# Layer 1's query, key and value projected first, and eleven modulation units moved

## The edit

Layer 1's units are projected in the order queries, keys, values, then c and u by halves, then b: `IN_ORDER`. Its attention is cut into five steps (`attend`) that stand behind units 5, 6, 7 and 9 of that order and in the middle of the last unit. The convolution and its product with the gate are done by halves, the latter straight from PSUM (`conv`, `conv_gate`). The concatenation of layer 1 gets tiles of its own (`cat_own`) and four parts; its first out-projection unit multiplies chunks 4 to 7, 0 and 1 first and waits for the last part only before chunks 2 and 3. Rotated queries and keys lie in another tile.

Layer 0: modulation units 21, 22 and 23 leave the attention. Two stand behind the out-projection, one behind the transposes that follow (`GAP_MODS`). Layer 1: sections 0, 1, 3 and 4 (16 units) stay in layer 0's last arrays; section 2's four units stand at the layer boundary (three before the transposes, one behind them), section 5's four behind layer 1's out-projection (two and two), loaded on POOL's queue into buffers of their own (`late_raw`). The folds: section 2's after the fourth projection unit of layer 1; section 5's, in both layers, in expert array 3. Layer 0's cached keys are transposed after unit 2, and ACT copies them out one unit later. Two ring slots of layer 1, those of array 0, now wait until the late units are multiplied, since these lie in them.

```diff
+IN_ORDER = (list(range(12)), [6, 7, 8, 9, 2, 4, 3, 5, 0, 1])
-NEXT_GROUPS = [(s, q) for s in range(3) for q in ((0, 1), (2, 3))] + [(s, q) for s in range(3, 6) for q in ((0, 1), (2,), (3,))]
+NEXT_SECS = [0, 1, 3, 4]
+NEXT_GROUPS = [(s, q) for s in NEXT_SECS for q in ((0, 1), (2,), (3,))]
+EDGE_UNITS = [(2, q) for q in range(4)]
+LATE_UNITS = [(5, q) for q in range(4)]
+LATE_FOLD = 3
-ATT_MODS = [list(range(16, 24)), []]
+ATT_MODS = [list(range(16, 21)), []]
+GAP_MODS = [list(range(21, 24)), []]
...
+        late_raw = [whole(part(FEAT_AT, KC * TOK)), T(4096, 2, D), whole(raw_third), whole(pf[:, 0:2 * D])]
...
                 elif slot == RING - 1:
                     sp.wait_ge(cat_lo_done, cat_parts(l + 1))
                     sp.wait_ge(stored, 16 * (4 if l == 0 else 6))
+                    if l == 1:
+                        sp.wait_ge(next_mm, LATE_FROM + len(LATE_UNITS))
...
                     sp.wait_ge(slots_mm, (l - 1) * ARRAYS + RING_USERS[slot][-1] + 1)
+                    if slot == RING - 2:
+                        sp.wait_ge(next_mm, LATE_FROM + len(LATE_UNITS))
...
+                if l == 0:
+                    load_gap(0)
+                    load_gap(1)
                 load_shared(l)
+                if l == 0:
+                    load_gap(2)
...
                     pool.wait_ge(normed, 2 * G)
+                    pool.wait_ge(next_mm, LATE_FROM)
                     pool.dma_start(kc_in1, A["cache_att_k"][0, 0]).then_inc(cache_k_in, 16)
...
+                for i, (s, q) in enumerate(LATE_UNITS if l == 1 else []):
+                    pool.dma_start(late_raw[i], mod_source(1, s, q)).then_inc(late_loaded[i], 16)
                 keep_gate(l, 1)
```

ACT's order in layer 1, called before a unit's copy, and DVE's, called before and behind the split of the next unit:

```diff
+            def attention(at):
+                if at == 3:
+                    act.wait_ge(ms_ready, 1)
+                    nc.scalar.activation(small[:, 80:92], small[:, 92:104], ACT.Sqrt, scale=1.0 / P, bias=K("rms_eps")) \
+                        .then_inc(rms_ready, 1)
+                elif at == 5:
+                    qk_copy(0)
+                    qk_copy(1)
+                elif at == 6:
+                    qk_copy(2)
+                    qk_copy(3)
+                    act.wait_ge(cache_t, 2)
+                    nc.scalar.activation(kc_t1, ...).then_inc(cache_t_out, 1)
+                elif at in (7, 8):
+                    softmax_exp(1, at - 7)
+                elif at == 9:
+                    probs_copy(1, (6, 7, 0))
...
+                    if l == 1 and n == 3:
+                        rms_sums()
+                    elif l == 1 and n == 4:
+                        rms()
+                    elif l == 1 and n == 5:
+                        rope()
+                    elif l == 1 and n == 6:
+                        softmax_context(1, (6, 7, 0))
+                    elif l == 1 and n == 7:
+                        softmax_latent(1, (6, 7, 0))
+                    elif l == 1 and n == 8:
+                        normalise(sc_lat, 2 * P, 4)
+                    split_to(next_split(l, n))
...
+                    elif l > 0 and n == 2:
+                        edge_rows()
+                        link(V.memset(z_pad, 0.0))
+                    elif l > 0 and n in (6, 8):
+                        conv(n // 2 - 3)
+                    elif l > 0 and n == 7:
+                        normalise(sc_ctx, P, 3)
+                    elif l > 0 and n == 4:
+                        edge_section_out()
+                    elif l > 0 and n == 9:
+                        conv_gate(0)
```

TensorE's order:

```diff
+                if l == 1:
+                    edge_mods(range(3))
                 x_turned(l, 0)
+                if l == 1:
+                    edge_mods(range(3, 4))
...
+                    elif (l, n) == (1, 9):
+                        by_features(u, 4 + SPLIT_NO[u] % 2, lambda: attend(4))
...
+                    if l == 1 and n == 3:
+                        edge_fold()
+                    if l == 1 and n in (4, 5, 6, 8):
+                        attend((4, 5, 6, 8).index(n))
-                    if l == 0 and n == 1:
+                    if l == 0 and n == 2:
                         pe.wait_ge(cache_k_in, 16)
...
-                pe.wait_ge(cat_hi_done, cat_parts(l + 1))
-                pe.wait_ge(cat_lo_done, cat_parts(l + 1))
+                pe.wait_ge(cat_lo_done, cat_parts(l + 1) - l)

                 for n in range(OUT_UNITS):
                     by_tokens(out_unit(l, n), n, n == OUT_UNITS - 1)
-                    if n == 1 and l == 0:
-                        section_fold(5)
+                if l == 0:
+                    mods(GAP_MODS[0][:2])
+                else:
+                    late_mods(range(2))
                 x_turned(l, 1)
+                if l == 0:
+                    mods(GAP_MODS[0][2:])
+                else:
+                    late_mods(range(2, 4))
```

More of the change, by code:

```diff
@@ L1136, in softmax_in, with softmax_latent @@
                 V.tensor_tensor(sc_ctx, ctx, along(mx, P), ALU.subtract).then_inc(centred, 1)
+            def softmax_latent(l, banks):
+                own, cached = (ps[:, b, :].rearrange("p (h t) -> p h t", h=H) for b in banks[1:])
+                mx_own, mx_cached = small[:, 152:156], small[:, 156:160]
                 dve.wait_ge(scores, 2 * l + 2)
@@ L1568, in _ @@
                     section_out(4)
-                else:
-                    split_to(out_unit(l, 1))
-                for part in range(l, cat_parts(l + 1) - cat_parts(l)):
+                for part in range(cat_parts(l + 1) - cat_parts(l)):
+                    if l == 1 and part == 3:
+                        conv_gate(1)
                     cat_lo(l, part)
-                if l == 0:
-                    section_rows(5)
                 split_to(out_unit(l, 1))
@@ L1584, in _ @@
                 make_x(l, 1, 2, 3)
+                late_rows(l)
                 route(l)
@@ L1706, in by_tokens @@
                         pe.wait_ge(main_hi, SPLIT_NO[u] + 1)
[L1707 to L1708 removed]
                     out = ps[:, bank + 1, 0:UNIT] if last_out and g == 1 else ps[:, bank, g * UNIT:(g + 1) * UNIT]
[L1710 to L1713 removed]
+                    for ks in order:
+                        if ks == [2, 3] and g == 0:
+                            pe.wait_ge(cat_lo_done, cat_parts(2))
+                        hh = [(hi[:, k, c], w[0][:, k]) for k in ks] + [(lo[:, k, c], w[0][:, k]) for k in ks]
+                        hl = [(hi[:, k, c], w[1][:, k]) for k in ks]
+                        parts(out, hh, first=ks == order[0], last=False)
+                        if g == 0:
+                            pe.wait_ge(main_lo, SPLIT_NO[u] + 1)
+                        ins = parts(out, hl, first=False, last=ks == order[-1])
                     if last_out and g == 0:
```

360 lines of the change are left out of this document (221 added, 139 removed).

## The program it belongs to

```python
def adaln(cond, w_mod, b_mod):
    m = jax.nn.silu(cond) @ w_mod + b_mod
    return jnp.split(m, 6, axis=-1)

def odd_mixer_lat(h, w_in, w_out, conv_w, qn_g, kn_g, kc, vc):
    b_g, c_g, u, q, k, v = split(h @ w_in)          # 512, 512, 512, 512, 256, 256 wide
    conv = b_g * short_conv(c_g * u, conv_w)        # 3 taps along the tokens
    q, k = axial_rope(rms_norm(q, qn_g)), axial_rope(rms_norm(k, kn_g))
    att = attend(q, concat(k, kc), concat(v, vc))   # 4 heads, 2 key-value heads
    return concatenate([conv, att]) @ w_out

yp = post_norm(yp, op, mp[2], ln_g[l, 0], ln_b[l, 0])
yp = post_norm(yp, moe_ffn(modulate(yp, mp[3], mp[4]), *moe_w), mp[5], ln_g[l, 1], ln_b[l, 1])
```

## Where the time went without the edit

| | |
|---|---|
| median of 3 runs | 1160.86 us (1160.75 to 1165.44) |
| profiled execution | 1168.8 us, its span 1166.6 us |
| mean granted clock of TensorE | 0.965 |
| PE, DVE, ACT, POOL busy | 92%, 46%, 34%, 4% of the span |
| expert arrays of layer 0, of layer 1 | from about 209 us to 618 us, from about 767 us to 1148 us |
| moved by DMA | 303.23 MB, of which 256 loads of 512 KB for each of the three kinds of expert weights |

### Profiler output for the unedited kernel

One profiled execution on the slowest core, in us unless ns is written; L12 is line 12 of the kernel. 1 busy time (PEld: TensorE's weight loads), 2 busy tenths in 40 slices (PEclk: granted clock), 3 DMA queues, 4 the chain that ended last, 5 costly groups with the idle time before them and its releaser, 6 DMA issues.

```text
span 1166.6 us, 30686 instructions
## 1 busy us (share of the span) xinstructions
PE 1074.2 (92%) x12932; PEld 700.7 (60%) x12932; DVE 537.8 (46%) x1125; ACT 402.0 (34%) x768; POOL 51.9 (4%) x85
## 2 busy tenths in 40 slices
PE   4699998999999999999995987899999999999993
PEld 2589887555555555555544986765555555555541
DVE  0433556644444443334328485664434433444436
ACT  0463333233333333222225452423333333333331
POOL 1010010000000000110000101000000000000000
PEclk9799998999999999999997998899999999999997
DMA  9987785699999997455424763459999999600000
GB/s 332 328 294 248 272 311 197 234 409 408 408 408 408 407 407 288 175 213 188 166 81 152 195 234 110 190 203 396 408 408 408 408 408 408 241 2 3 2 2 36
DMA packets 106222, 303.23 MB, mean 260 GB/s; under 512 B 9148, under 2 KB 40156, under 8 KB 106088
## 3 DMA queue, kind: packets, MB, share of 16 engines
q1 hardware_dynamic: 94176, 262.17, 58.7%
q0 software_dynamic: 10576, 37.20, 9.1%
q10 hardware_dynamic: 1336, 1.92, 0.5%
HBM read 500.06 MB, written 2.52 MB: 431 GB/s over the span
## 4 chain that ended last, share of the span: by engine, by line
PE 85%; DVE 7%; DMA 3%; ACT 2%; SPq 2%; issue 1%; DVEq 0%; ACTq 0%
PE ps L1598 82%; PE ps L1601 3%; DMA slab<-in_w_mod 2%; SPq L615 2%; DMA temp<-in_cache_na_k 1%; DVE small L1265 1%; DVE slab L1083 1%; DVE temp L1263 1%; DVE temp L1260 1%; DVE x_lo L1343 0%; SPq L527 0%; DVE lo_main L1039 0%; ACT slab L947 0%; DVE x_tok L1291 0%; ACT temp L813 0%
## 5 line engine op out<-in xcount | busy, mean ns | idle before, releaser
L1598 PE MATMUL ps<-slab 128*32 128x256 f32 (+2 forms) x7792 | 542.6, 422 | 2.8 <-ACT ex L949 2.1
L1598 PEld LDWEIGHTS ps<-slab 128*32 128x32 f32 (+1 forms) x7792 | 259.5, 111 | 265.3 <-issue 141.9
L1474 DVE SCALAR_TENSOR_TENSOR o_lo<-ps,ex,o_hi 128x512 fp32r<-128x512 f32 x192 | 143.7, 750 | 174.3 <-ACT o_hi L953 169.7
L953 ACT ACTIVATE o_hi<-ps,ex 128x512 fp32r<-128x512 f32 x192 | 132.1, 688 | 205.3 <-PE ps L1598 194.6
L943 ACT ACTIVATE slab<-ps 128x128 f32<-128x128 f32 x96 | 26.7, 278 | 268.4 <-PE ps L1598 268.4
L1457 DVE TENSOR_TENSOR ex<-slab,ps 128x128 f32<-128x128 f32 x96 | 27.6, 288 | 190.1 <-ACT slab L943 190.1
L1039 DVE TENSOR_TENSOR lo_main<-slab,hi_main 128x2048 fp32r<-128x2048 f32 x30 | 68.7, 2290 | 89.7 <-ACT hi_main L771 89.6
L1598 PE MATMUL ps<-pick_at,x_hi 128*128 128x256 f32 x384 | 106.3, 309 | 0.8 <-DVE slab L1380 0.6
L1598 PEld LDWEIGHTS ps<-pick_at,x_hi 128*128 128x128 f32 x384 | 72.1, 188 | 39.6 <-issue 36.8
L1598 PE MATMUL ps<-pick_at,x_lo 128*128 128x256 f32 x384 | 95.5, 282 | 0.0
L1380 DVE COPY slab<-ps 128x512 f32<-128x512 f32 x96 | 66.3, 691 | 52.2 <-PE ps L1598 52.2
(11 more groups left out here) (236 smaller groups left out, 981.1 us busy)
## 6 DMA issues: line engine op xcount, KB each, us to landing
slab<-in_exp_w_gate SPq DMA_DIRECT2D x256, 512.0 KB
slab<-in_exp_w_up SPq DMA_DIRECT2D x256, 512.0 KB
slab<-in_exp_w_down SPq DMA_DIRECT2D x256, 512.0 KB
slab<-in_w_mod SPq DMA_DIRECT2D x24, 1024.0 KB, 11.9
slab<-in_w_in_even SPq DMA_DIRECT2D x12, 1024.0 KB, 11.2
slab<-in_w_in_odd SPq DMA_DIRECT2D x10, 1024.0 KB, 6.7
temp<-in_w_mod POOLq DMA_DIRECT2D x8, 1024.0 KB, 5.7
slab<-in_w_mod POOLq DMA_DIRECT2D x8, 1024.0 KB, 6.5
```

The costliest lines, as they stand in the source:

```text
L953: nc.scalar.activation(o_hi[:, c * 512:(c + 1) * 512], ps[:, 6 + c, :], ACT.Copy, scale=slot_gate[:, j % 2:j % 2 + 1]).then_inc(o_hi_out, 1)
L1474: V.scalar_tensor_tensor(out=o_lo[:, cols], in0=ps[:, 6 + c, :], scalar=slot_gate[:, j % 2:j % 2 + 1], in1=o_hi[:, cols].bitcast(F32), op0 ...
L1598: return nc.tensor.matmul(out, w, x, start=start, stop=stop)
```

## Measured

The edit saved 2.6% of the run time.

| | before | changed |
|---|---|---|
| median (lowest to highest) | 1161.14 us (1160.75 to 1165.44), 4 runs | 1131.12 us (1129.71 to 1132.48), 4 runs |
| profiled execution: own time, span | 1168.8, 1166.6 us | 1132.48, 1130.4 us |
| TensorE busy | 92% | 94% |

The ratio is 0.9738, 95% interval 0.9715 to 0.9761: 30.0 us faster, where 32.4 were forecast (1128.5). Run again in a later set, the changed kernel gave 1131.83 us beside 1162.94 for the kernel before (0.9723, 0.9699 to 0.9747).

The account below looks back on a forecast made before the run. TensorE, 92% busy, was taken as the bound. 3.0 + 2.5 + 1.1 + 8.0 + 16.6 - 1.0 + 2.2 = 32.4 us off 1168.8 gives 1136.4; less 7.9 to the median, 1128.5 us, range 1119 to 1139.

Parts of the forecast that it names:

- Cached keys, 3.0: Layer 0's projections: turning the cached keys one unit later avoids a wait and half clock; gain 3.0 us (1.5 to 4.0).
- Attention of layer 0, 2.5: Layer 0's attention without modulation units 21 to 23: gain 2.5 us (1.0 to 3.0), with about 1 us of new idle.
- Fold out of the out-projection, 1.1: Layer 0's out-projection: section 5's fold leaves it for expert array 3, gaining 1.1 us there.
- Norm of layer 0, 0 for its units: Norm behind layer 0's out-projection: units 21 to 23 fit into idle time, cost nothing; 1.0 us each if late.
- Boundary, 0: Layer boundary: section 2's units fit into TensorE's idle time and their transfers arrive in time; time change nothing.
- Layer 1's projections and attention, 16.6: Layer 1, first unit to out-projection: 69.8 us instead of 86.4, gain 16.6; 19 or 10 in other cases.
- Late transfers and fold, 0 and -1.0: Behind layer 1's out-projection: late units' transfers land in time and cost nothing; the late fold costs 1.0 us in the experts.
- Clock, 2.2: Both norms and the boundary: filled holes keep TensorE's clock up; 2.2 us taken, between 0 and 5.9, minus 1 possible.
- A: Rival, chance 0.13: DVE paces layer 1's projections, so their gain is 8 us and the time 1137 us.
- B: Rival, chance 0.10: late units' weights miss the end of layer 1's out-projection by 2 to 6 us; 1133 us.
- C: Rival, chance 0.10: the clock holds in every hole and layer 1's end is on time; 1122 us.
- D: Rival, chance 0.03: layer 1's first expert arrays start with an empty ring and transfers pace them; plus 44 us, 1172 us.

## Review

### Why the prediction was right, and where it was not

The mechanism and the place of the gain were as forecast; 1131.1 lies in the range, and 2.6 above the forecast. Two things that the prediction didn't have met in that number: terms read from one long execution that the typical one doesn't give back in full, and clock terms that came out near their sum by luck. By its own steps:

1. **Cached keys, 3.0: the step that failed.** The stretch itself came out as said (15.2 us in the kernel with this edit alone, 15.8 in the changed one), but that kernel is at 1.0002 of before. The 19.2 us that it was measured against belong to the execution of the earlier trace rows, whose wait of 1.78 and half clock two other profiles don't have (16.1 and 16.8), and what is left may go into unit 20's wait. In the changed kernel the term was not tested by itself. At 3.0 us it is larger than the whole miss of 2.6.
2. **Attention of layer 0, 2.5: right.** 27.38 to 24.92, and some 2.5 over the means of all profiles; against the second profile of before only 0.5 to 1.0 (25.94 to 24.92 or 25.40), since the removed wait varies by execution. The idle about 1 us came as said (1.05), but I left out that TensorE then may start the out-projection at half clock.
3. **Fold out of the out-projection, 1.1: mostly taken back there.** 24.55 to 24.72; the fold is gone, and half clock at the start costs 1.45 (24.72 against 23.27 at full clock, which two of seven profiles had).
4. **Norm of layer 0, 0 for its units: right.** Units 21 and 22 stand ahead of the transposes and unit 23 in the idle behind them, of which 1.57 us are left; TensorE waits for none of their transfers.
5. **Experts of layer 0, 8.0:** 7.9.
6. **Boundary, 0:** 0.0, and undoing it leaves it at 14.66.
7. **Layer 1's projections and attention, 16.6:** 15.7 in the first profile, 15.1 to 17.6 by pairing all four. TensorE's wait ahead of the out-projection was 1.30 (2.2 forecast), for the low part of the concatenation as laid out. No unit waited for its low part.
8. **Late transfers and fold, 0 and -1.0:** none waited for, and the experts of layer 1 are 1.0 longer. (4.2 and 2.9 MB at 343 GB/s are 20.7 us, not the 20.4 of the text; against its 21 us that changes nothing.)
9. **Clock, 2.2: near in the sum by luck, wrong in the places.** In stage lengths the norm of layer 0 gave 1.97 and layer 1's 1.83 (units put back where they were), 3.8 together; the boundary gave nothing, though 1.5 had been counted there. Against that stands the start at half clock under 3 (1.45 in five of seven profiles), for which I had counted at most 1, and at another place; and layer 1's first unit kept its half-clock start in half of the profiles. That all this ends near 2.2 was not foreseen.

Last, the step from the profiled execution to the median. 7.9 us were taken off and the terms kept whole, because they "carry over". Terms 1 and 2 hang on waits for transfers, and the 7.9 lie in the first five stages, with terms 1, 2 and a part of 9. Measured from the long first profile the gain is 36.2 us in span, from the second 28.3, and in the medians 30.0.

The signs named ahead came: layer 1's out-projection 70.7 us behind its first unit, the expert loops 7.9 shorter and 1.0 longer, layer 0's out-projection 2.8 us sooner against unit 4 (1.3 against the second profile of before). The rivals: A didn't come (TensorE has no wait between layer 1's first unit and the out-projection), B neither, C's clock held in two of three holes. D: with four late units ahead, the first arrays of layer 1 take what they took before (7.89 and 8.39 for the second and third, then 7.58), except where the moved fold stands (chain that ended last, third to fifth array, changed kernel):
```profile
756.47 8.39 PE ps L1732 x102
...
765.08 8.57 PE ps L1732 x158
...
773.87 7.59 PE ps L1732 x96
```
The 8.57 is 7.58 and the fold's 1.0, and from 773.87 on one array follows another every 7.80. In 800 to 850 before, and in the expert stretches of the page after, the rate is 408 to 409 GB/s. The Trainium skill's "DMA: Bandwidth & Descriptors" (Where 436 GB/s comes from) has about 358 as the limit of one core, half of what a memory gives that two cores share. Here one core runs alone, and 358 is too low as its limit by these traces; the price of D worked out from it (1160) fell with it.

On the clock rule of "TensorE: Matmul & The Clock Gate" (Part 4: PE-mode transpose) in the Trainium skill: by it the term would be near 0, if the holes held transposes alone. What the traces show is a clock of 1.00 where modulation units, or products of constants, stand around the transposes (19.83 us), and 0.84 where only the transposes are left (21.66). The rule isn't contradicted; I applied it to a stage that had more in it than transposes.

Still open: why layer 0's out-projection began at half clock in 5 of 7 profiles and layer 1's first unit in 3 of 6, with the same work ahead in each. The runs show that it varies, and that it didn't come in three profiles each with activity ahead, not what decides it in one execution. Open too is what the cached keys' new place is worth in the changed kernel, and how much of the two norms' 3.8 us reaches the kernel's time.

### What to carry to other kernels

Before a stall on a DMA goes into a forecast, see whether it stands in a second profiled execution, and whether a later wait takes the gain back: three of the 32 us that I counted didn't show in the kernel's time when that edit was made alone. Work taken out of a busy stretch leaves idle time, and the price of that idle time can stand in the next stage, as half clock; follow it one stage further. And work moved into a hole shortens that stage as well where TensorE's own matmuls are part of what sets its length (the two norms, 1.8 to 2.0 us each), but not where another engine's chain does (the boundary, 14.64 us at clock 0.68 and at 1.00).

### What the runs showed of the hardware

- In one profile each, 32 products of 128x32 by 128x256 around 16 transposes keep the granted clock at 1.00 through a stage that has 0.84 without them, and shorten it from 21.66 to 19.83 us, though nobody reads their result.
- The moment at which the clock falls and rises shifts between executions of one kernel against nearly the same idle stretches: the first transposes behind 3.46 us of idle took 1.97 us in one profile of the changed kernel and 1.31 in the other, and the first unit's first eight matmuls 2.04 and 1.19. The stage behind is 1.9 us longer or shorter by it. It is not all of the scatter: the profiled execution with the shorter stage was the slower one (1133.53 against 1132.48), since its start took 2.1 us more.
- Holding all expert transfers of layer 1 until 739 us cost nothing measurable (1.0005, interval 0.9989 to 1.0022). An estimate of the reason: six slots of 1.5 MB take some 23 us at 408 GB/s, so the ring would be full at 762, and the first expert matmuls of that profile start at 763.05.
